# Gated attention's values in rounded products, the last attention in blocks of 128, and one gate tile evicted earlier

## The chip, the cores and the metric

One NeuronCore of a Trainium2 chip runs the whole program: two transformer blocks one behind the other, on 256 tokens of width 2048. The metric is device time in microseconds for one execution. Shorter is better. The program is one launch; its weights stream in from HBM while it runs.

## The reference

The first block is an mLSTM mixer with a convolution branch and a feed-forward part. The second block has two layers: gated linear attention (4 heads, keys of 256, values of 512) and latent attention (16 heads, 128 plain and 64 rotary dimensions). The change lies in these two layers. Cut to what it touches:

```python
# gated linear attention, per head, chunks of 64 tokens
A = einsum('bhncd,bhnsd->bhncs', q_e, k_e)      # scores, masked causally
o_intra = einsum('bhncs,bhnsv->bhncv', A, v)    # scores weight the values
...                                             # plus the state carried over chunks
o = rms_norm(o, g_onorm)
return (o * silu(gate)) @ w_out
# latent attention, per head, query blocks of 128 tokens
s = einsum('bqhd,bkhd->bhqk', qb, k) * scale    # d = 128 + 64
p = softmax(where(k_idx <= q_idx, s, min))
o = einsum('bhqk,bkhv->bqhv', p, v)
return (o * silu(gate)) @ w_out
```

The kernel writes the carried state of the gated attention as further score blocks between chunks, so that one product of a 256x256 score matrix with the values gives the head's output.

## The kernel before, in words

All tensors lie with features on the 128 partitions and the 256 tokens (T) along the free dimension; P is 128. The work on TensorE is a chain of *units*. A unit is 128x1024 weights, one DMA of 512 KB into one of four slots of `raw`. ScalarE rounds a unit into `w_hi` (type fp32r, read by TensorE in one pass), VectorE writes the remainder `w_lo = raw - w_hi`. The activations are split in the same way (`n_hi`, `n_lo`, `og_hi`, ...). Each weight tile then takes three rounded products: hi with hi, hi with lo, lo with hi (lines 673 to 675 in `feature_tile`, lines 714 to 716 in `token_tiles`). Unit u can be rounded only when TensorE is done with unit u-4 in the same slot; in the code `split(name, i, j)` at step j prepares unit j+4. Each engine's program is written out by hand, step j by step j, and each engine runs its own in order. Semaphores join them.

A head of the gated attention (`gla(i)`) has 24 units. Units 0 to 7 make queries and keys, 8 to 15 the values (512 columns, in the banks `tok`), 16 to 23 the four gate tiles. After unit 15 TensorE makes the scores (line 984, plain fp32, into `att[0]`). VectorE meanwhile scales the values into `vg` and copies the allowed part of the scores into `a_t`. After units 16 and 17 TensorE weights the values with the scores (lines 995 and 996, plain fp32: for each of four value tiles one matmul of 256 columns for the first 128 keys and one of 128 columns for the others). A plain fp32 matmul stands in the trace as two records, a rounded one as one.

At the end of a head, step j=22, VectorE makes `o_norm` (four tiles, line 2257), multiplies three of them with the gate (`product`, line 2155), and prepares w_lo of the next head's unit 2 (the unit numbered 26 from this head's start). At step 23 it evicts the last gate tile from PSUM (line 2182, tile `o_sg`), writes the low part of the third product (`low`, line 2161), the fourth product and its low part, and then w_lo of unit 27. ScalarE applies Silu to each gate tile (line 1544), rounds the products into `og_hi` (line 1548) and rounds units in between. GpSimd writes the low parts of the first two products (line 2724).

Latent attention (`mla(i)`, four heads at a time) makes logits in `scores` (lines 1146 and 1147), plain fp32: queries 0 to 127 see 128 keys, queries 128 to 255 see 256 keys. `outputs` weights the values (lines 1164 and 1165) with one matmul of 256 columns and one of 128. The first block's attention has the same kind of product in three matmuls of 128 columns (`weighted_values`, lines 820 to 822).

Of the kernel before, what the change touches and what calls it, by code (L numbers as in the profile page):

```python
# [18 lines left out]
P = 128  # L19
T = 256  # L20
# [48 lines left out]
def program(nc, x_in, stream_in, params_in, v_bias_in, gk2_in, positions_in, out):  # L69
    fp32, fp32r, i32 = mybir.dt.float32, mybir.dt.float32r, mybir.dt.int32  # L70
    ALU = mybir.AluOpType
# [24 lines left out]
    with ctx:  # L96
# [159 lines left out]
        k_l = a.place("k_l", [P, 2, T])  # L256
        a_t = a.place("a_t", [P, 2, T])
        kept = a.place("kept", [P, P])
        q_sb = a.place("q_sb", [P, 2, T])
        vg = a.place("vg", [P, 2, G_DV])  # L260
        o_sb = a.place("o_sb", [P, 4, T])
        o_sq = a.place("o_sq", [P, 4, T])

        a = Arena(y_at)
# [206 lines left out]
        gscores_ready = sem("gscores_ready")  # L471
        at_ready = sem("at_ready")
        gpv_ready = sem("gpv_ready")
        osb_ready = sem("osb_ready")
# [181 lines left out]
        def _(pe):  # L656
# [298 lines left out]
            def gla(i):  # L955
# [33 lines left out]

                pe.wait_ge(at_ready, 5 * i + 5)  # L990
                pe.wait_ge(tok_taken, FREE + 2 * count(3, "gla", i, 1))
                for v in range(4):
                    o = att[1 + v // 2][:, (v % 2) * T:(v % 2 + 1) * T]
                    vv = slice(v * P, (v + 1) * P)
                    nc.tensor.matmul(o, vg[:, 0, vv], a_t[:, 0, :], start=True, stop=False)  # L995
                    last = nc.tensor.matmul(o[:, P:T], vg[:, 1, vv], a_t[:, 1, P:T], start=False, stop=True)
                last.then_inc(gpv_ready, 1)
# [140 lines left out]
            def scores(i, n):  # L1138

                pe.wait_ge(qrope_ready, FREE + 8 * i + 4 * (n // 2 + 1))  # L1140

                pe.wait_ge(ptr_ready, FREE + 4 * i + max(n - 1, 0))
                for t, (at, width) in enumerate(((0, P), (P, T))):
                    tt = slice(t * P, (t + 1) * P)
                    o = att[n % 2][:, at:at + width]
                    nc.tensor.matmul(o, qn[:, n, tt], kn[:, n, 0:width], start=True, stop=False)  # L1146
                    last = nc.tensor.matmul(o, q_rope[:, n // 2, tt], kr_m[:, n % 2, 0:width],  # L1147
                                            start=False, stop=True)
                last.then_inc(logits_ready, 1)
# [8 lines left out]
            def outputs(i, n):  # L1158

                pe.wait_ge(aout_ready, FREE + 4 * i + 2 * (n // 2))  # L1160
                pe.wait_ge(ptr_ready, FREE + 4 * i + n + 1)
                o = att[2 + n % 2][:, 0:T]
                vv = slice(n * A_V, (n + 1) * A_V)
                nc.tensor.matmul(o, va[:, 0, vv], probs_t[:, n % 2, 0:T], start=True, stop=False)  # L1164
                nc.tensor.matmul(o[:, P:T], va[:, 1, vv], probs_t[:, n % 2, T:3 * P], start=False, stop=True)\
                    .then_inc(apv_ready, 1)
# [51 lines left out]
        def _(act):  # L1218
# [286 lines left out]
            def gla(i):  # L1505
                for j in range(24):
                    if isinstance(i, int) and j in (2, 3):
                        gate_logs(((0,), (1, 2, 3))[j - 2])
                    if j == 4:
# [9 lines left out]
                        nc.scalar.activation(e_end[:, :, :], to_end[:, :, :], ACT.Exp,  # L1519
                                             scale=1.0 / G_TAU).then_inc(decays_ready, 1)  # L1520
                    if j == 18:
                        act.wait_ge(gpv_ready, i + 1)
# [224 lines left out]
        def _(dve):  # L1747
# [401 lines left out]
            def gla(i):  # L2149
                first = isinstance(i, int)  # L2150

                def product(n):

                    dve.wait_ge(osg_ready, 4 * i + (n + 1))
                    nc.vector.tensor_tensor(o_norm[:, n, :], o_norm[:, n, :], o_sg[:, n, :],
                                            ALU.mult).then_inc(og_ready, 1)
# [7 lines left out]
                for j in range(24):  # L2164
# [7 lines left out]
                    if j in (5, 7):  # L2172
# [5 lines left out]
                            .then_inc(acc_taken[n], 1)  # L2178
                    if j in (17, 19, 21, 23):
                        n = (j - 17) // 2  # L2180
                        unit_is_done("gla", i, j)
                        nc.vector.tensor_tensor(o_sg[:, n, :], acc[n % 2][:, 0:T], rstd[:, :], ALU.mult)\
                            .then_inc(acc_taken[n % 2], 1)
                        if n == 3:
                            low(2)
                            product(3)
                            low(3).then_inc(oglo_ready_dve, 1)
                    if first and j == 2:
# [38 lines left out]
                    if j == 15:  # L2227
                        unit_is_done("gla", i, j)
                        for t in range(2):
                            nc.vector.tensor_scalar(vg[:, t, :], tok[t][:, :], rcol[:, t:t + 1], None, ALU.mult)\  # L2230
                                .then_inc(tok_taken, 1)
                    if j == 16:
# [4 lines left out]
                        for s in range(2):  # L2237
                            for p, lo, hi in ((CHUNK, 0, CHUNK), (P, CHUNK, P)):
                                at = s * P
                                nc.vector.copy_predicated(  # L2240
                                    a_t[0:p, s, at + lo:at + hi], kept[0:p, lo:hi].bitcast(i32),
                                    att[0][0:p, s * T + at + lo:s * T + at + hi]).then_inc(at_ready, 1)
                    if j == 20:

# [3 lines left out]
                    if j == 22:  # L2248
# [7 lines left out]
                        for v in range(4):  # L2256
                            chain.step(nc.vector.scalar_tensor_tensor(
                                out=o_norm[:, v, :], in0=o_sb[:, v, :], scalar=pcols("g_gla")[:, v:v + 1],
                                in1=o_rstd[:, :], op0=ALU.mult, op1=ALU.mult))
                        chain.wait()  # L2260
                        for n in range(3):
# [653 lines left out]
```

## Time and profile before

| what | value |
|---|---|
| time, median of 3 runs | 2106.05 us (2104.96 to 2106.27) |
| profiled execution, its own time | 2104.19 us |
| its span in the trace | 2102.5 us |
| TensorE (PE) busy | 2076.0 us, 99% |
| VectorE (DVE) busy | 1347.8 us, 64% |
| ScalarE (ACT) busy | 1163.7 us, 55% |
| DMA | 394.03 MB, 187 GB/s |
| mean granted TensorE clock | 0.996 |

The profiled execution took 1.7 us more than its span: that is what lies around the first and the last recorded instruction. TensorE's records overlap, since a matmul is recorded from its start to the end of its drain; what one costs is the distance from its start to the start of the next.

### The profile page before, as it was taken

Reading aid. Unit: us, or ns where it says so; the run is one execution under the profiler, and the core shown is the slowest. Engines: PE = TensorE matmul, PEld = TensorE weight load, DVE = VectorE, ACT = ScalarE, POOL = GpSimd, SP = SyncE. Lnnn points to the kernel's source line nnn. Section 1 sums busy time; section 2 is a strip of 40 time slices with the busy share of each in tenths; the row PEclk is TensorE's granted clock in tenths of the full one; section 3 lists DMA queues with packets and bytes.
Section 4 is the critical chain, followed back from the end, with each engine's and each line's share of the span. In section 5 each row is a group of like instructions: output and inputs, shape, how many; then the busy total and the mean of one; then the engine's idle time right before and its main releaser. Section 6 shows DMA issues by size and latency. Waiting matters only on the chain.

```text
span 2102.5 us, 47555 instructions
## 1 busy us (share of the span) xinstructions
PE 2076.0 (99%) x17505; PEld 2043.1 (97%) x17505; DVE 1347.8 (64%) x1787; ACT 1163.7 (55%) x1567; POOL 236.1 (11%) x278
## 2 busy tenths in 40 slices
PE   7999999999999999999999999999999999999997
PEld 7999999999999999999999999989999999999997
DVE  7875675555557777777775555566656558766644
ACT  7655455555456556565564545465545546666643
POOL 0000001100111111111111101101011210111111
PEclk9999999999999999999999999999999999999999
DMA  6555555555556555555556666655555555555453
GB/s 238 184 186 180 182 185 194 191 193 195 178 193 208 191 193 192 193 193 193 193 192 196 212 223 209 209 175 182 167 176 191 169 185 185 171 167 164 161 175 134
DMA packets 108508, 394.03 MB, mean 187 GB/s; under 512 B 12049, under 2 KB 12177, under 8 KB 108194
## 3 DMA queue, kind: packets, MB, share of 16 engines
q1 hardware_dynamic: 108288, 392.87, 56.8%
q8 instruction: 39, 0.64, 0.1%
q10 hardware_dynamic: 162, 0.36, 0.0%
q14 instruction: 19, 0.16, 0.0%
HBM read 391.09 MB, written 2.10 MB: 187 GB/s over the span
## 4 chain that ended last, share of the span: by engine, by line
PE 96%; DVE 2%; ACT 1%; DMA 1%; issue 0%; SPq 0%; DVEq 0%; ACTq 0%
PE acc L673 28%; PE acc L674 28%; PE acc L675 28%; PE tok L714 2%; PE tok L716 2%; PE tok L715 2%; DVE w_lo L1765 1%; PE att L1146 1%; DMA raw<-stream_in 1%; PE att L1147 0%; ACT w_hi L1236 0%; PE att L1164 0%; PE att L995 0%; PE att L984 0%; PE att L1154 0%
## 5 line engine op out<-in xcount | busy, mean ns | idle before, releaser
L1765 DVE TENSOR_TENSOR w_lo<-raw,w_hi 128x1024 fp32r<-128x1024 f32 x730 | 901.8, 1247 | 567.0 <-ACT w_hi L1236 563.9
L1236 ACT ACTIVATE w_hi<-raw 128x1024 fp32r<-128x1024 f32 x729 | 760.1, 1057 | 573.0 <-PE acc L675 453.1
L673 PE MATMUL acc<-n_hi,w_hi 128*128 128x256 f32 x3350 | 930.8, 278 | 0.5 <-DVE w_lo L1765 0.4
L674 PE MATMUL acc<-n_lo,w_hi 128*128 128x256 f32 x3350 | 926.7, 277 | 0.0
L675 PE MATMUL acc<-n_hi,w_lo 128*128 128x256 f32 x3350 | 926.6, 277 | 0.0
L673 PEld LDWEIGHTS acc<-n_hi,w_hi 128*128 128x128 f32 x3350 | 630.2, 188 | 2.4 <-issue 1.3
L674 PEld LDWEIGHTS acc<-n_lo,w_hi 128*128 128x128 f32 x3350 | 630.4, 188 | 0.3
L675 PEld LDWEIGHTS acc<-n_hi,w_lo 128*128 128x128 f32 x3350 | 630.2, 188 | 0.0
L673 PE MATMUL acc<-f_hi,w_hi 128*128 128x256 f32 x688 | 189.9, 276 | 0.0
L674 PE MATMUL acc<-f_lo,w_hi 128*128 128x256 f32 x688 | 189.9, 276 | 0.0
L675 PE MATMUL acc<-f_hi,w_lo 128*128 128x256 f32 x688 | 189.9, 276 | 0.0
L673 PEld LDWEIGHTS acc<-f_hi,w_hi 128*128 128x128 f32 x688 | 129.2, 188 | 0.0
L674 PEld LDWEIGHTS acc<-f_lo,w_hi 128*128 128x128 f32 x688 | 129.2, 188 | 0.0
L675 PEld LDWEIGHTS acc<-f_hi,w_lo 128*128 128x128 f32 x688 | 129.2, 188 | 0.0
L2693 POOL TENSOR_TENSOR f_lo<-f_act,f_hi 128x256 f32 x43 | 57.9, 1345 | 413.7 <-ACT f_hi L1450 413.7
L2611 POOL TENSOR_TENSOR sumsq<-sumsq,square 128x256 f32<-128x256 f32 x62 | 46.7, 753 | 417.7 <-ACT square L1245 209.5
L714 PE MATMUL tok<-w_hi,n_hi 128*128 128x256 f32 (+1 forms) x256 | 86.0, 336 | 0.4 <-DVE w_lo L1765 0.4
L716 PE MATMUL tok<-w_hi,n_lo 128*128 128x256 f32 (+1 forms) x256 | 86.0, 336 | 0.0
L715 PE MATMUL tok<-w_lo,n_hi 128*128 128x256 f32 (+1 forms) x256 | 85.9, 336 | 0.0
L673 PE MATMUL acc<-mo_hi,w_hi 128*128 128x256 f32 x256 | 72.0, 281 | 0.0
L675 PE MATMUL acc<-mo_hi,w_lo 128*128 128x256 f32 x256 | 71.9, 281 | 0.0
L674 PE MATMUL acc<-mo_lo,w_hi 128*128 128x256 f32 x256 | 71.9, 281 | 0.0
(425 smaller groups left out, 3101.5 us busy)
## 6 DMA issues: line engine op xcount, KB each, us to landing
raw<-stream_in SPq DMA_DIRECT2D x736, 512.0 KB, 4.6
x<-x_in SPq DMA_DIRECT2D x4, 512.0 KB, 7.7
key_raw<-stream_in SPq DMA_DIRECT2D x2, 1024.0 KB, 8.3
out<-x SPq DMA_DIRECT2D x8, 256.0 KB, 2.1
v_bias<-v_bias_in SPq DMA_DIRECT2D x1, 512.0 KB, 6.2
par<-params_in ACTq DMA_DIRECT2D x1, 287.0 KB, 5.0
pos_i<-positions_in SPq DMA_DIRECT2D x1, 128.0 KB, 6.1
gk<-gk_in ACTq DMA_DIRECT2D x1, 68.0 KB
```

Of the source, the lines that this page charges most:

```text
L673: nc.tensor.matmul(out, w_hi[:, s, wc], hi[:, k, :], start=first, stop=False)
L674: nc.tensor.matmul(out, w_hi[:, s, wc], lo[:, k, :], start=False, stop=False)
L675: return nc.tensor.matmul(out, w_lo[:, s, wc], hi[:, k, :], start=False, stop=last)
L714: nc.tensor.matmul(o, hi[:, k0 + k, tt], w_hi[:, s, wc], start=k == 0, stop=False)
L715: nc.tensor.matmul(o, hi[:, k0 + k, tt], w_lo[:, s, wc], start=False, stop=False)
L716: last = nc.tensor.matmul(o, lo[:, k0 + k, tt], w_hi[:, s, wc], start=False, stop=k == n_k - 1)
L1146: nc.tensor.matmul(o, qn[:, n, tt], kn[:, n, 0:width], start=True, stop=False)
L1236: nc.scalar.activation(w_hi[:, s, :], raw[:, s, :], ACT.Copy).then_inc(hi_ready, 1)
L1765: nc.vector.tensor_tensor(w_lo[:, s, :], raw[:, s, :], w_hi[:, s, :].bitcast(fp32), ALU.subtract).then_inc(lo_ready, 1)
L2611: ins = gp.tensor_tensor(sumsq[:, :], sumsq[:, :], square[:, m, :], ALU.add)
L2693: gp.tensor_tensor(f_lo[:, i, :], f_act[:, :], f_hi[:, i, :].bitcast(fp32), ALU.subtract)\
```

## The change

There are three parts. Line numbers of the diff's new side are not those of the profile.

1. The gated attention's weighting. `vg` becomes `vg_hi` (ScalarE, from `tok`, scaled by a column) and `vg_lo` (VectorE, the remainder); `a_t` becomes `a_hi` (ScalarE) and `a_lo` (VectorE). TensorE weights with three rounded products in place of one plain one.
2. In the latent attention, matmuls of 256 columns are cut into two of 128.
3. The eviction of the last gate tile moves from step 23 to step 22, ahead of the products.

```diff
@@ tiles @@
-        a_t = a.place("a_t", [P, 2, T])
+        a_t = Arena(normed_at).place("a_t", [P, 2, T])
-        vg = a.place("vg", [P, 2, G_DV])
+        vg_hi = a.place("vg_hi", [P, 2, G_DV], fp32r)
+        vg_lo = a.place("vg_lo", [P, 2, G_DV], fp32r)
+        a_hi = Arena(square_at).place("a_hi", [P, 2, T], fp32r)
+        a_lo = Arena(normed_at + 8 * T).place("a_lo", [P, 2, T], fp32r)
@@ TensorE, gla @@
-                pe.wait_ge(at_ready, 5 * i + 5)
+                pe.wait_ge(alo_ready, i + 1)
...
-                    nc.tensor.matmul(o, vg[:, 0, vv], a_t[:, 0, :], start=True, stop=False)
-                    last = nc.tensor.matmul(o[:, P:T], vg[:, 1, vv], a_t[:, 1, P:T], start=False, stop=True)
+                    nc.tensor.matmul(o, vg_hi[:, 0, vv], a_hi[:, 0, :], start=True, stop=False)
+                    nc.tensor.matmul(o, vg_hi[:, 0, vv], a_lo[:, 0, :], start=False, stop=False)
+                    nc.tensor.matmul(o, vg_lo[:, 0, vv], a_hi[:, 0, :], start=False, stop=False)
+                    nc.tensor.matmul(o[:, P:T], vg_hi[:, 1, vv], a_hi[:, 1, P:T], start=False, stop=False)
+                    nc.tensor.matmul(o[:, P:T], vg_hi[:, 1, vv], a_lo[:, 1, P:T], start=False, stop=False)
+                    last = nc.tensor.matmul(o[:, P:T], vg_lo[:, 1, vv], a_hi[:, 1, P:T], start=False, stop=True)
@@ TensorE, mla scores and outputs @@
-                for t, (at, width) in enumerate(((0, P), (P, T))):
+                for b, (t, k) in enumerate(((0, 0), (1, 0), (1, 1))):
...
-                nc.tensor.matmul(o, va[:, 0, vv], probs_t[:, n % 2, 0:T], start=True, stop=False)
+                nc.tensor.matmul(o[:, 0:P], va[:, 0, vv], probs_t[:, n % 2, 0:P], start=True, stop=True)
+                nc.tensor.matmul(o[:, P:T], va[:, 0, vv], probs_t[:, n % 2, P:T], start=True, stop=False)
@@ ScalarE, gla @@
+                    if j == 15:
+                        unit_is_done("gla", i, j)
+                        act.wait_ge(rcol_ready, 1)
+                        for t in range(2):
+                            nc.scalar.activation(vg_hi[:, t, :], tok[t][:, :], ACT.Identity,
+                                                 scale=rcol[:, t:t + 1]).then_inc(vghi_ready, 1)
+                    if j == 16:
+                        act.wait_ge(at_ready, 5 * i + 5)
+                        nc.scalar.activation(a_hi[:, :, :], a_t[:, :, :], ACT.Copy).then_inc(ahi_ready, 1)
@@ VectorE, gla @@
-                    if j in (17, 19, 21, 23):
-                        n = (j - 17) // 2
-                        unit_is_done("gla", i, j)
-                        nc.vector.tensor_tensor(o_sg[:, n, :], acc[n % 2][:, 0:T], rstd[:, :], ALU.mult)\
-                            .then_inc(acc_taken[n % 2], 1)
-                        if n == 3:
-                            low(2)
-                            product(3)
-                            low(3).then_inc(oglo_ready_dve, 1)
+                    if j in (17, 19, 21):
+                        gate_scaled(j)
+                    if j == 23:
+                        low(2)
+                        product(3)
+                        low(3).then_inc(oglo_ready_dve, 1)
...
-                            nc.vector.tensor_scalar(vg[:, t, :], tok[t][:, :], rcol[:, t:t + 1], None, ALU.mult)\
+                            dve.wait_ge(vghi_ready, 2 * i + t + 1)
+                            nc.vector.scalar_tensor_tensor(
+                                out=vg_lo[:, t, :], in0=tok[t][:, :], scalar=rcol[:, t:t + 1],
+                                in1=vg_hi[:, t, :].bitcast(fp32), op0=ALU.mult, op1=ALU.subtract)\
                                 .then_inc(tok_taken, 1)
...
+                        dve.wait_ge(ahi_ready, i + 1)
+                        nc.vector.tensor_tensor(a_lo[:, :, :], a_t[:, :, :], a_hi[:, :, :].bitcast(fp32),
+                                                ALU.subtract).then_inc(alo_ready, 1)
...
                             chain.step(nc.vector.scalar_tensor_tensor(
                                 out=o_norm[:, v, :], in0=o_sb[:, v, :], scalar=pcols("g_gla")[:, v:v + 1],
                                 in1=o_rstd[:, :], op0=ALU.mult, op1=ALU.mult))
+                        gate_scaled(23)
                         chain.wait()
                         for n in range(3):
                             product(n)
```

`gate_scaled(j)` holds the four lines that stood under `if j in (17, 19, 21, 23)`: the wait for unit j and the eviction into `o_sg`.

On VectorE, at the end of the first head, the order before is this, from the reciprocal of the norm to the w_lo of unit 27:

```order
L2251 RECIPROCAL o_rstd<-o_std 128x256
L2257 SCALAR_TENSOR_TENSOR o_norm<-o_sb,par,o_rstd 128x256 x4
L2155 TENSOR_TENSOR o_norm<-o_norm,o_sg 128x256 x3
L1765 TENSOR_TENSOR w_lo<-raw,w_hi 128x1024
L2182 TENSOR_TENSOR o_sg<-acc,rstd 128x256
L2161 TENSOR_TENSOR og_lo<-o_norm,og_hi 128x256
L2155 TENSOR_TENSOR o_norm<-o_norm,o_sg 128x256
L2161 TENSOR_TENSOR og_lo<-o_norm,og_hi 128x256
L1765 TENSOR_TENSOR w_lo<-raw,w_hi 128x1024
```

On VectorE at the same place of the changed kernel, with its own line numbers:

```order
L2282 RECIPROCAL o_rstd<-o_std 128x256
L2288 SCALAR_TENSOR_TENSOR o_norm<-o_sb,par,o_rstd 128x256 x4
L2177 TENSOR_TENSOR o_sg<-acc,rstd 128x256
L2183 TENSOR_TENSOR o_norm<-o_norm,o_sg 128x256 x3
L1786 TENSOR_TENSOR w_lo<-raw,w_hi 128x1024
L2189 TENSOR_TENSOR og_lo<-o_norm,og_hi 128x256
L2183 TENSOR_TENSOR o_norm<-o_norm,o_sg 128x256
L2189 TENSOR_TENSOR og_lo<-o_norm,og_hi 128x256
L1786 TENSOR_TENSOR w_lo<-raw,w_hi 128x1024
```

The eviction of `o_sg` has moved ahead of the three products and of the w_lo of unit 26; the number of instructions is the same.

On TensorE, the first head's whole weighting before (the numbers behind names are the program's own):

```order
L995 MATMUL att1<-a_t_131,vg_134 128x256
L996 MATMUL att1<-a_t_131,vg_134 128x128
L995 MATMUL att1<-a_t_131,vg_134 128x256
L996 MATMUL att1<-a_t_131,vg_134 128x128
L995 MATMUL att2<-a_t_131,vg_134 128x256
L996 MATMUL att2<-a_t_131,vg_134 128x128
L995 MATMUL att2<-a_t_131,vg_134 128x256
L996 MATMUL att2<-a_t_131,vg_134 128x128
```

On TensorE at the same place of the changed kernel, the first of the four value tiles:

```order
L1001 MATMUL att1<-a_hi_136,vg_hi_134 128x256
L1002 MATMUL att1<-a_lo_137,vg_hi_134 128x256
L1003 MATMUL att1<-a_hi_136,vg_lo_135 128x256
L1004 MATMUL att1<-a_hi_136,vg_hi_134 128x128
L1005 MATMUL att1<-a_lo_137,vg_hi_134 128x128
L1006 MATMUL att1<-a_hi_136,vg_lo_135 128x128
```

Each value tile now takes six rounded matmuls, three of 256 columns and three of 128, where two plain ones stood; a head has 24 where it had 8.

## Rows read from the trace of the kernel before

**Rows 1.** The page: busy time, share of the span and instructions of each engine.

```profile
PE 2076.0 (99%) x17505; PEld 2043.1 (97%) x17505; DVE 1347.8 (64%) x1787; ACT 1163.7 (55%) x1567; POOL 236.1 (11%) x278
```

**Rows 2.** TensorE's waits: line, releaser, us in total, times, longest.

```profile
PE att L765 <- DVE w_hi L1759: 8.7, 1, 8.7
...
PE tok L714 <- DVE w_lo L1765: 0.4, 1, 0.4
```

**Rows 3.** Timeline of TensorE at the first head's weighting: start us, us, instruction, xcount.

```profile
1413.25 0.28 PE L673 MATMUL acc<-n_hi,w_hi 128*128 128x256 f32 x1
...
1414.27 0.59 PE L995 MATMUL att<-a_t,vg 128*128 128x256 f32 x2
...
1414.92 0.60 PE L995 MATMUL att<-a_t,vg 128*128 128x256 f32 x2
...
1417.01 0.28 PE L674 MATMUL acc<-n_lo,w_hi 128*128 128x256 f32 x1
```

**Rows 4.** Timeline of weight loads (PEld) behind the gated layer's output.

```profile
1734.88 0.19 PEld L732 LDWEIGHTS att<-ones_r,zeros_r 128*128 128x128 f32 x1
1734.99 0.52 PEld L737 LDWEIGHTS att<-ones,sumsq 128*128 128x128 f32 x4
```

**Rows 5.** Timeline of TensorE, the first block's weighting in 128 columns.

```profile
64.69 0.38 PE L820 MATMUL att<-weighted,vm 128*128 128x128 f32 x2
...
66.02 0.60 PE L823 MATMUL att<-weighted,ones 128*128 128x256 f32 x2
```

**Rows 6.** Timeline of TensorE, latent attention: two heads' outputs, then one head's scores.

```profile
1829.03 0.59 PE L1164 MATMUL att<-probs_t,va 128*128 128x256 f32 x2
...
1830.34 0.39 PE L1146 MATMUL att<-kn,qn 128*128 128x128 f32 x2
...
1831.65 0.39 PE L1146 MATMUL att<-kn,qn 128*128 128x128 f32 x2
```

**Rows 7.** Timeline of VectorE and ScalarE, first head, scores to weighting.

```profile
1407.11 1.41 DVE L2230 TENSOR_SCALAR vg<-tok,rcol 128x512 f32<-128x512 f32 x2 [0.33 <-PE tok L716]
...
1409.77 0.60 DVE L2240 COPY_PREDICATED a_t<-kept,att 64x64 f32<-64x64 int32 x4
...
1417.22 1.07 ACT L1526 ACTIVATE o_sb<-att 128x512 f32<-128x512 f32 x2
```

**Rows 8.** Timeline of VectorE, end of the second head.

```profile
1503.34 1.67 DVE L2257 SCALAR_TENSOR_TENSOR o_norm<-o_sb,par,o_rstd 128x256 f32<-128x256 f32 x4
1505.13 1.10 DVE L2155 TENSOR_TENSOR o_norm<-o_norm,o_sg 128x256 f32<-128x256 f32 x3
1506.15 1.22 DVE L1765 TENSOR_TENSOR w_lo<-raw,w_hi 128x1024 fp32r<-128x1024 f32 x1
1507.29 0.41 DVE L2182 TENSOR_TENSOR o_sg<-acc,rstd 128x256 f32<-128x256 f32 x1
1507.62 1.18 DVE L2161 TENSOR_TENSOR og_lo<-o_norm,og_hi 128x256 f32 x1
...
1509.84 0.42 DVE L2161 TENSOR_TENSOR og_lo<-o_norm,og_hi 128x256 f32 x1 [0.70 <-ACT og_hi L1548]
1510.66 1.23 DVE L1765 TENSOR_TENSOR w_lo<-raw,w_hi 128x1024 fp32r<-128x1024 f32 x1 [0.40 <-ACT w_hi L1236]
```

**Rows 9.** Timeline of GpSimd and ScalarE, the same place.

```profile
1506.63 1.89 POOL L2724 TENSOR_TENSOR og_lo<-o_norm,og_hi 128x512 f32 x1 [14.96 <-ACT og_hi L1548]
...
1506.79 1.28 ACT L1544 ACT_TABLE_LOAD   x1
1508.09 0.42 ACT L1544 ACTIVATE o_sg<-o_sg 128x256 f32<-128x256 f32 x1
```

**Rows 10.** Timeline of TensorE, the same place.

```profile
1511.78 0.28 PE L675 MATMUL acc<-n_hi,w_lo 128*128 128x256 f32 x1
...
1512.17 0.28 PE L674 MATMUL acc<-n_lo,w_hi 128*128 128x256 f32 x1
```

**Rows 11.** Busy time by stretch: us, PE, PEld, DVE, ACT, POOL, granted clock, DMA.

```profile
1739.00:1743.00 4.00, 3.48 (x18) 3.52 (x19) 3.96 (x8) 1.79 (x4) 0.00 (x0) 0.57 0.11 45
```

More of the change, by code:

```diff
@@ L472, in program @@
         at_ready = sem("at_ready")
+        vghi_ready = sem("vghi_ready")
+        ahi_ready = sem("ahi_ready")
+        alo_ready = sem("alo_ready")
         gpv_ready = sem("gpv_ready")
@@ L1142, in scores @@
                 pe.wait_ge(ptr_ready, FREE + 4 * i + max(n - 1, 0))
-                for t, (at, width) in enumerate(((0, P), (P, T))):
+                for b, (t, k) in enumerate(((0, 0), (1, 0), (1, 1))):
                     tt = slice(t * P, (t + 1) * P)
-                    o = att[n % 2][:, at:at + width]
-                    nc.tensor.matmul(o, qn[:, n, tt], kn[:, n, 0:width], start=True, stop=False)
-                    last = nc.tensor.matmul(o, q_rope[:, n // 2, tt], kr_m[:, n % 2, 0:width],
+                    kk = slice(k * P, (k + 1) * P)
+                    o = att[n % 2][:, b * P:(b + 1) * P]
+                    nc.tensor.matmul(o, qn[:, n, tt], kn[:, n, kk], start=True, stop=False)
+                    last = nc.tensor.matmul(o, q_rope[:, n // 2, tt], kr_m[:, n % 2, kk],
                                             start=False, stop=True)
@@ L2150, in gla, with gate_scaled @@
                 first = isinstance(i, int)
+                def gate_scaled(j):
+                    n = (j - 17) // 2
+                    unit_is_done("gla", i, j)
+                    nc.vector.tensor_tensor(o_sg[:, n, :], acc[n % 2][:, 0:T], rstd[:, :], ALU.mult)\
+                        .then_inc(acc_taken[n % 2], 1)
                 def product(n):
```

## The prediction, made before the changed kernel was run

> **What bounds the kernel now.** I read the page first. TensorE is busy for 2076.0 of 2102.5 us [rows 1]: only a shorter stream of matmuls, or fewer of its stalls, can shorten the kernel by much. The list of its waits comes second. It has eight entries, 8.7 us for the longest, at the program's start, and 0.4 us for the shortest [rows 2]; none of the eight lies in a line that the change edits. So the change is worth what it does to TensorE's stream, plus stalls too small for that list. The third view is the timeline, read by distances between starts. A rounded matmul of 256 columns steps by 0.113 us: nine steps from 1413.25 to 1414.27 [rows 3].
>
> **Part 1: weighting in rounded products.** Before, one head's weighting runs from 1414.27 to 1417.01, and this includes one rounded step of the next tile [rows 3]: 2.74 - 0.11 = 2.63 us. One of the four value tiles takes 0.65 us (1414.27 to 1414.92). Afterwards a head takes twelve rounded matmuls of 256 columns, 12 x 0.113 = 1.36 us, and twelve of 128 columns. The trace has no rounded matmul of 128 columns, so I bound its step. From below: behind the gated layer's output stands a rounded matmul that moves only two columns, and the weight load after its own begins 0.11 us later (1734.88 to 1734.99); the four plain loads behind it, each followed by one moving column, take 0.52 us in all, 0.19 of it the last load, so 0.11 each [rows 4]. A 128x128 load of four-byte weights therefore occupies its port for 0.11 us, however few columns move, and every matmul brings its own load (17505 of each [rows 1]). From above: a plain matmul of 128 columns costs 0.22 us, six of them in 1.33 us in the first block's attention (64.69 to 66.02) [rows 5], as two records of 0.111 us each. A rounded matmul is one record with one load like these, so I take 0.111 us. The head then takes 1.36 + 12 x 0.111 = 2.69 us, 0.06 more than before; four heads: +0.25 us. Three rounded passes save nothing over four plain ones, since the narrow half pays for loading instead of moving.
>
> The Trainium skill has another price, in "TensorE: Matmul & The Clock Gate", section "Back-to-back issue gap": N / 2.4 + 2.5 ns from one isolated matmul to the next, which is 56 ns at 128 columns, and 81 ns for a sustained stream of loads and matmuls of that width. By the first an estimate of this part is -2.4 us for four heads, by the second -1.2, where the rows give +0.25. The 0.11 us between two four-byte loads [rows 4], with next to no columns moved, speaks against both figures here; the first is the second rival below.
>
> The operands cost work elsewhere. ScalarE gets two evictions of 128x512 and one copy of that size per head; its nearest row, two evictions of 128x512, takes 1.07 us, so about 0.55 each [rows 7]. VectorE's two operations on `tok` stay two, of 0.7 us now (1.41 for both), and wait for ScalarE's; `a_lo` is one more of at most 0.75 us. On the path: the scores' end lets `a_t` be written by 1410.37 (1409.77 + 0.60) [rows 7]. The new `vg_hi` ahead of `vg_lo` delays VectorE by some 0.6 us, then come `a_hi`, 0.6, and `a_lo`, 0.7: about 1412.3, and TensorE wants them at 1414.27. Two units of gate tiles, TensorE's work from the scores to there, hide all this with 1.9 us to spare. Behind ScalarE's new waits stand the roundings of units 19 and 20, which TensorE wants only after the weighting. I set 0; without the cover it would be about 2 us a head.
>
> **Part 2: blocks of 128.** The columns stay the same: a head's logits move 768 before and after, its outputs 384. Only the step changes. Two heads' outputs take 1.31 us (1829.03 to 1830.34), one head's scores 1.31 us (1830.34 to 1831.65) [rows 6]. Each of the two becomes six plain matmuls of 128 columns, which take 1.33 us [rows 5]: +0.02 us for two heads' outputs, +0.02 for one head's scores. Sixteen heads: 16 x (0.01 + 0.02) = +0.5 us. The mechanism is that of part 1: a block of 128 columns is held by its load, a block of 256 by its columns.
>
> **Part 3: the eviction.** At the second head's end VectorE starts the four `o_norm` operations from 1503.34 at 0.40 apart, so a fifth could start at 1504.94; the first product starts at 1505.13, since it waits for the last result [rows 8]. The moved eviction fills that hole; it occupies VectorE for 0.33 us (1507.29 to 1507.62). The products then start at 1505.27, 0.14 us later. Unit 23 is done by then: TensorE came to unit 27 at 1511.89 (below), and units 24 to 26, each 24 x 0.113 us, put the end of unit 23 at 1503.7. What follows is a chain: products, `og_hi` on ScalarE, GpSimd's low part (1506.63, 1.89 us), ScalarE's table load (1506.79) and Silu (1508.09, 0.42) [rows 9]. VectorE itself reaches `low(2)` 0.19 us earlier. But before, this operation took 1.18 us and ended 0.28 after GpSimd's, where the same operation a moment later, with GpSimd idle, took 0.42 [rows 8, 9]. I read that as waiting for GpSimd, which now ends 0.14 later. So the fourth product, its rounding, and the w_lo of unit 27 all come 0.14 later. That w_lo ended at 1511.89 (1510.66 + 1.23), just when TensorE came to it: from 1511.78 to 1512.17 two steps took 0.39 us instead of 0.23, a stall of 0.16 us [rows 8, 10]. This stall grows to 0.30 at the ends of the second and third head: +0.3 us. Bounds: if `low(2)` does not wait for GpSimd, the stall vanishes, -0.3; if all four head ends lose 0.3, +1.2.
>
> **Sum.** +0.25 + 0.5 + 0.3 = +1.05 us. The profiled execution's 2104.19 us (span 2102.5 and 1.7 around it) becomes 2105.2; the median of the runs shown stands 1.86 us above the profiled one, so it becomes 2106.05 + 1.05 = 2107.1 us. A difference of 0.2%, 4.2 us, is about what a measurement can tell from no change; I forecast no change.
>
> **The rivals.**
> - *Slower: narrow rounded matmuls at the plain price.* If a rounded matmul of 128 columns takes as many passes as a plain one, each costs 0.22 us [rows 5]: a head takes 1.36 + 2.64 = 4.00 us, +1.37, four heads +5.5. With +0.8 from parts 2 and 3: 2112.4 us, +0.30%. For it: no row shows a rounded matmul between 2 and 256 columns. Against it: two moving columns stepped by 0.11 [rows 4], though so few columns would hide extra passes. It decides from a step of 0.18 us: 4 x (1.36 + 12 x 0.18 - 2.63) + 0.8 = 4.4. Chance 0.14.
> - *Less: the load hides.* If a narrow rounded matmul costs half of a wide one, 0.057 us, a head takes 2.04 us, -0.59; four heads -2.35, with +0.8: 2104.5 us, -0.07%. Against it speak the loads of 0.11 us [rows 4]. Chance 0.10.
> - *The hand-off at the head's end breaks*, or the operands of part 1 come late: a few tenths to 1 us more a head, 2108 to 2111. Chance 0.04.
> - *Something faster by over 4 us.* The one place I see outside the edits: behind the gated layer the granted clock falls to 0.57 on average over 4.00 us (1739 to 1743) [rows 11], part of it at the lower of the two levels, 1.2 GHz, after TensorE sat idle for the norm. If the later arrival spares that, 1.7 us return at most; if it doubles, 1.7 are lost. Even with the second rival that gives 2102.8, -0.15%. Chance of more: 0.04, for what I do not see.
>
> **How the numbers follow.** The forecast has 0.68; its own range is 2105 to 2109.5, from part 3's bounds and the 1.7 us of the clock. The range 2104.0 to 2110.0 adds the second rival and the smaller of the hand-off's losses; it leaves out the first rival and the tails, under 2 in 10. Slower by over 0.2%: 0.14 for the first rival and 0.03 for the hand-off. Faster: 0.04. Same: the remaining 0.79.
>
> **What would show it.** Right: in the changed trace the narrow rounded matmuls start 0.11 us apart, one head's weighting takes 2.69 us; a latent head's scores take 1.33; the two-step gap at the end of the second and third head is near 0.53 us; TensorE does not wait for `a_lo`. Wrong: a narrow step of 0.2 us (first rival) or 0.06 (second), a gap ahead of the weighting, or `low(2)` at 0.42 us with no stall at the head's end.

## The result, and the profile after

| kernel | median, lowest to highest | ratio to before, 95% interval |
|---|---|---|
| before | 2105.72 us (2104.87 to 2107.10, 8 runs) | |
| changed | 2099.32 us (2097.11 to 2102.06, 8 runs) | 0.9971 [0.9961, 0.9981] |

The change saves 6.4 us. The forecast was no change, from a sum of +1.05 us. The profiled execution of the changed kernel took 2099.60 us, its span 2097.8. (Lines 673, 674 and 675, the three rounded products of a tile, are 679, 680 and 681 in the changed kernel.) The page, busy time of TensorE, against [rows 1]:

```profile
PE 2071.6 (99%) x17633; PEld 2041.8 (97%) x17633; DVE 1347.7 (64%) x1791; ACT 1170.5 (56%) x1579; POOL 237.8 (11%) x278
```

128 matmul records more, and 4.4 us less busy time. First the places that the prediction priced. The first head's weighting in the timeline of TensorE, against [rows 3] (start us, us, instruction, count):

```profile
1414.60 0.28 PE L1001 MATMUL att<-a_hi,vg_hi 128*128 128x256 f32 x1
...
1414.95 0.22 PE L1004 MATMUL att<-a_hi,vg_hi 128*128 128x128 f32 x1
1415.02 0.28 PE L1005 MATMUL att<-a_lo,vg_hi 128*128 128x128 f32 x1
1415.13 0.27 PE L1006 MATMUL att<-a_hi,vg_lo 128*128 128x128 f32 x1
1415.24 0.33 PE L1001 MATMUL att<-a_hi,vg_hi 128*128 128x256 f32 x1
1415.41 0.28 PE L1002 MATMUL att<-a_lo,vg_hi 128*128 128x256 f32 x1
...
1417.30 0.34 PE L679 MATMUL acc<-n_hi,w_hi 128*128 128x256 f32 x1
1417.47 0.28 PE L680 MATMUL acc<-n_lo,w_hi 128*128 128x256 f32 x1
```

From the first product to the second step of the next tile is 2.87 us (1414.60 to 1417.47); [rows 3] had 2.74 for the same stretch. A narrow step is 0.11 us, except the first behind a wide one (0.07, 1414.95 to 1415.02), and the wide step behind a narrow one is 0.17. Two latent heads' outputs, then one head's scores, against [rows 6]:

```profile
1830.07 0.38 PE L1175 MATMUL att<-probs_t,va 128*128 128x128 f32 x2
...
1831.41 0.39 PE L1157 MATMUL att<-kn,qn 128*128 128x128 f32 x2
...
1832.75 0.39 PE L1157 MATMUL att<-kn,qn 128*128 128x128 f32 x2
```

1.34 us each, where [rows 6] show 1.31. So every edited place costs a little more. The saving lies in places that the change doesn't touch. Busy time by stretch of before, then of the changed kernel (us, PE, PEld, DVE, ACT, POOL, granted clock, DMA): one stretch between two attention groups, and 70 us of the last output stage.

```profile
1850.00:1860.00 10.00, 10.00 (x87) 10.00 (x87) 9.14 (x12) 5.80 (x7) 1.39 (x2) 1.00 0.65 202
2010.00:2080.00 70.00, 70.00 (x597) 70.00 (x596) 28.32 (x24) 33.15 (x51) 9.60 (x13) 1.00 0.54 177
```

```profile
1850.00:1860.00 10.00, 10.00 (x91) 10.00 (x90) 8.56 (x13) 6.66 (x8) 1.43 (x2) 1.00 0.55 169
2010.00:2080.00 70.00, 70.00 (x620) 70.00 (x619) 30.70 (x26) 33.69 (x51) 9.14 (x13) 1.00 0.52 172
```

Both rows show TensorE busy throughout at a granted clock of 1.00 (2.4 GHz), with the same 256-column rounded products, and yet 597 of them against 620. A record lasts 0.28 us, so the count covers 70.28 us: 117.7 ns a step before, 113.4 after. How such a stretch begins, in the timeline of before and then of the changed kernel:

```profile
1998.96 0.38 PE L1165 MATMUL att<-probs_t,va 128*128 128x128 f32 x2
1999.10 0.36 PE L673 MATMUL acc<-mo_hi,w_hi 128*128 128x256 f32 x1
1999.30 0.28 PE L674 MATMUL acc<-mo_lo,w_hi 128*128 128x256 f32 x1
1999.41 0.28 PE L675 MATMUL acc<-mo_hi,w_lo 128*128 128x256 f32 x1
1999.53 0.28 PE L673 MATMUL acc<-mo_hi,w_hi 128*128 128x256 f32 x1
...
2089.28 0.28 PE L673 MATMUL acc<-mo_hi,w_hi 128*128 128x256 f32 x1
```

```profile
1997.73 0.39 PE L1177 MATMUL att<-probs_t,va 128*128 128x128 f32 x2
1997.88 0.37 PE L679 MATMUL acc<-mo_hi,w_hi 128*128 128x256 f32 x1
1998.08 0.28 PE L680 MATMUL acc<-mo_lo,w_hi 128*128 128x256 f32 x1
1998.20 0.28 PE L681 MATMUL acc<-mo_hi,w_lo 128*128 128x256 f32 x1
1998.31 0.28 PE L679 MATMUL acc<-mo_hi,w_hi 128*128 128x256 f32 x1
...
2084.67 0.28 PE L679 MATMUL acc<-mo_hi,w_hi 128*128 128x256 f32 x1
```

The stage starts 1.2 us earlier and reaches the same step 4.6 us earlier: 90.18 us before (1999.10 to 2089.28), 86.79 after. There are two **paces** of the rounded stream, 113.3 and 117.8 ns a step, and a stretch holds the one it began with. By the distances between starts, summed over all stretches of at least twelve of `feature_tile`'s rounded steps, the time above 113.33 ns a step is 11.75 us before and 5.57 after. Such a sum moves by up to 0.3 us with where a stretch is taken to end, so their difference is 5.7 to 6.2 us. That is more than the span lost (2102.5 - 2097.8 = 4.7); without it the changed span would be 1.0 to 1.5 us longer.

### The profile page after: what moved, and what is told of

Read it like the earlier page. It is cut to its first block, busy times and chain, and to the rows that moved or that the text cites. A ratio compares the mean times of both kernels' runs of the same rounds, so it can differ in the third digit from the quotient of the medians.

```text
span 2097.8 us, 47844 instructions
## 1 busy us (share of the span) xinstructions
PE 2071.6 (99%) x17633; PEld 2041.8 (97%) x17633; DVE 1347.7 (64%) x1791; ACT 1170.5 (56%) x1579; POOL 237.8 (11%) x278
## 4 chain that ended last, share of the span: by engine, by line
PE 97%; DVE 2%; ACT 0%; DMA 0%; issue 0%; SPq 0%; ACTq 0%; DVEq 0%
PE acc L679 28%; PE acc L681 28%; PE acc L680 28%; PE tok L720 3%; PE tok L722 2%; PE tok L721 2%; DVE w_lo L1786 1%; PE att L1157 1%; PE att L1158 1%; DMA raw<-stream_in 0%; PE att L990 0%; PE att L1165 0%; DVE squares_all L2419 0%; ACT w_hi L1248 0%; PE att L807 0%
## 5 line engine op out<-in xcount | busy, mean ns | idle before, releaser
L679 PE MATMUL acc<-og_hi,w_hi 128*128 128x256 f32 x256 | 71.9, 281 | 0.0
L681 PE MATMUL acc<-og_hi,w_lo 128*128 128x256 f32 x256 | 71.8, 281 | 0.0
L680 PE MATMUL acc<-og_lo,w_hi 128*128 128x256 f32 x256 | 71.8, 281 | 0.0
```

The costliest lines, as they stand in the source:

```text
L679: nc.tensor.matmul(out, w_hi[:, s, wc], hi[:, k, :], start=first, stop=False)
L680: nc.tensor.matmul(out, w_hi[:, s, wc], lo[:, k, :], start=False, stop=False)
L681: return nc.tensor.matmul(out, w_lo[:, s, wc], hi[:, k, :], start=False, stop=last)
```

## The experiments

Theories, as the expectations name them. **P**: the paces; part 2 leaves no plain 256-column block in the latent attention, and such a block set the slow pace. **R**: rounding saves time (part 1). **C**: blocks of 128 columns are cheaper in themselves. In the table, "excess" is the sum just explained, from the profiled execution. The ratio goes by the means, and each run was timed beside the kernel before, whose medians there were 2104.8 to 2105.5 us.

| run | median, lowest to highest (runs) | ratio to before | span | excess |
|---|---|---|---|---|
| p1_only | 2105.50 (2102.90 to 2107.67, 11) | 1.0001 [0.9992, 1.0010] | 2101.3 | 8.25 |
| p2_only | 2099.27 (2095.95 to 2100.10, 6) | 0.9969 [0.9957, 0.9981] | 2097.3 | 4.64 |
| p3_only | 2102.78 (2101.64 to 2106.40, 11) | 0.9993 [0.9984, 1.0002] | 2100.9 | 9.24 |
| last_output | 2105.09 (2103.32 to 2106.67, 11) | 1.0000 [0.9991, 1.0009] | 2104.3 | 11.69 |
| p2_outputs | 2107.09 (2099.72 to 2109.76, 12) | 0.9997 [0.9986, 1.0008] | 2105.8 | 13.60 |
| p2_scores | 2105.67 (2101.62 to 2108.21, 11) | 0.9995 [0.9987, 1.0004] | 2106.5 | 11.30 |
| pad_after | 2101.99 (2101.13 to 2105.58, 11) | 0.9984 [0.9975, 0.9993] | 2099.7 | 5.48 |
| one_block | 2102.13 (2098.71 to 2104.05, 11) | 0.9983 [0.9974, 0.9992] | 2100.3 | 8.29 |
| p2_reset | 2100.36 (2095.99 to 2102.16, 6) | 0.9966 [0.9954, 0.9978] | 2099.6 | 5.73 |
| after_reset | 2099.27 (2098.03 to 2103.19, 7) | 0.9970 [0.9959, 0.9982] | 2097.5 | 3.35 |
| p2_swap | 2096.43 (2095.91 to 2097.23, 5) | 0.9961 [0.9947, 0.9975] | 2094.7 | 1.61 |
| p2_swap_t | 2099.73 (2097.36 to 2100.43, 8) | 0.9975 [0.9965, 0.9986] | 2097.5 | 5.85 |
| before_swap | 2100.30 (2098.86 to 2103.70, 11) | 0.9979 [0.9970, 0.9988] | 2098.8 | 5.85 |

Span less excess lies between 2091.6 and 2095.2 in all thirteen, and the excess between 1.6 and 13.6: the paces carry most of what differs.

**Each part alone.** p1_only has the weighting and its operands of the diff, p2_only the scores and outputs, p3_only the moved `gate_scaled`.

> Before with part 1 alone (rounded weighting in the gated attention). Theory P (pace): the stream of rounded 256-column matmuls runs at one of two paces, 113.3 or 117.8 ns a step, and the plain matmuls ahead of a stretch decide which; the changed kernel gains because the blocks of 128 in latent attention let the stretches behind them run at 113.3. Part 1 alone then only pays for itself: a head's weighting 2.87 us instead of 2.74 counted to the second rounded step behind it, four heads, +0.5 us; the stretches behind the latent heads' outputs stay at 117.8. About 2106.2. Rival R (rounding): three rounded passes save TensorE time over four plain ones and this is the gain: 2099 to 2101.

> Before with part 2 alone (blocks of 128 in latent attention). Theory P: behind the last outputs 767 steps, behind three other heads' groups 119 each, behind the value tiles 3 x 48 and behind the transposes 3 x 47 steps change from 117.8 to 113.3 ns: 1409 x 4.45 ns = -6.3 us, and the blocks themselves cost +0.5: about 2099.9. Rival R (the gain is part 1's): the blocks cost +0.5 and nothing else moves: 2106.2.

> Before with part 3 alone (gate tile evicted ahead of the products). Theory P: the stalls at the heads' ends change by some tenths of a us, and with them where the slower pace begins in the gated layer's output (before: 5.5 us later than in a stall at the unit 27); together within 0.5 us of before. A theory in which the eviction shortens the end of each gated head gives -1 us or more.

The last stage in part 1 alone, then in part 2 alone:

```profile
2010.00:2080.00 70.00, 70.00 (x597) 70.00 (x596) 29.12 (x25) 33.81 (x51) 9.60 (x13) 1.00 0.51 173
```

```profile
1660.00:1730.00 70.00, 70.00 (x597) 70.00 (x596) 34.19 (x39) 32.02 (x50) 8.84 (x12) 1.00 0.57 187
2010.00:2080.00 70.00, 70.00 (x620) 70.00 (x619) 30.69 (x26) 33.67 (x53) 9.22 (x13) 1.00 0.51 170
```

R falls: rounding alone saves nothing. With the moved eviction alone the median lies 2.4 us below that of before, where at most 0.5 was expected, but the ratio's interval takes in no change. A gain clear of the noise comes with part 2 alone, and there with the pace behind the blocks (x620), while in the changed kernel the blocks themselves got dearer (1.34 us for 1.31), which speaks against C.

The other traces show that this is not the luck of two profiled executions. In all seven with the latent attention uncut (before, p1_only, p3_only, one_block, before_swap, map_before, map_reset) each of the last three groups has the same three slow stretches, and the last stage begins slow. In all seven with part 2 whole (the changed kernel, p2_only, pad_after, p2_reset, after_reset, p2_swap, p2_swap_t) the stretches of all four groups are fast, and so is the last stage, except in pad_after, which puts blocks ahead of it. All seven came into the groups at the fast pace; what cut blocks do behind a slow one, none of the seven shows.

The first attention's output stage (1660 to 1730) is at the slow pace in p2_only. Its pace is picked where TensorE hesitates (a step of 0.17 us at 1648.73 before), with no plain product at the place. Without parts 1 and 3 it is slow in all twelve traces, up to the idle blocks where a run puts some there; with one or both of them it is fast in four of five. That could have lowered the median of p3_only; it is not shown.

**Where the pace comes from.** last_output splits the outputs of the fourth head of each group only, p2_outputs all outputs, p2_scores all scores.

```
+ nc.tensor.matmul(o[:, 0:P], va[:, 0, vv], probs_t[:, n % 2, 0:P], start=True, stop=True)
+ nc.tensor.matmul(o[:, P:T], va[:, 0, vv], probs_t[:, n % 2, P:T], start=True, stop=False)
```

> Before, with only the last of each four heads' outputs cut into blocks of 128: four matmuls in the whole program are cut, scores and the other outputs stay at 256. Theory P: the end of the plain block decides, so the 767 steps behind the last outputs and the 3 x 119 behind the others run at 113.3: 1124 x 4.45 ns = -5.0 us, about 2100.8. Rival C (columns: each block of 128 is itself cheaper than half of one of 256): 4 of the 48 cut matmuls, at most a twelfth of the gain, 2105.2 or more.

> Before with only the outputs of the last attention in 128 columns (scores as before). Each output's 256-column block becomes two of 128; the blocks themselves cost at most 0.1 us over 16 heads. Theory P (pace: the 256-column plain block ahead of a rounded stretch decides at which of two paces, 113.3 or 117.8 ns a step, the stretch runs, and 128-column blocks carry the pace through): behind the heads' outputs nothing sets the slow pace any more; the 767 steps of the last stage run at 113.3 in the trace if the pace behind the last scores is the fast one, as it was before (1992.54, 113.5). Then about 2105.3 - 3.4 - 1.6 (three stretches of 119 steps) = 2100.3, range 2099 to 2102.5. Rival C (128 columns are cheaper in themselves, on scores and outputs alike): the outputs hold 32 of the 64 split pairs, so half of the gain, about 2102.3, with the rounded steps unchanged at 117.8 in the last stage. If neither: 2105.3.

> Before with only the scores of the last attention in 128 columns (outputs as before). Theory P: the outputs' 256-column blocks still set the slow pace ahead of the last stage (767 steps at 117.8), and the scores no longer set the fast one behind the first two outputs, so the two stretches of 47 behind scores and transposes go slow as well in four groups: 8 x 47 x 4.4 ns = 1.6 us, plus about 0.4 us for the blocks: about 2107.2, range 2105.3 to 2108. Rival C (128 columns cheaper in themselves): faster by half of the gain, about 2102.3.

In last_output the expectation missed. The last stage stayed slow (x596 in the same 70 us): the last plain block alone does not decide, as if 128-column blocks behind a 256-column one had carried the pace on. In p2_outputs it missed too. The profiled execution (2107.56 us) shows the slow pace from 1818.8 on through every stretch of the latent attention to the end:

```profile
1850.00:1860.00 10.00, 10.00 (x87) 10.00 (x86) 8.38 (x11) 6.10 (x9) 1.50 (x3) 1.00 0.51 150
2010.00:2080.00 70.00, 70.00 (x596) 70.00 (x596) 30.29 (x26) 32.75 (x50) 8.88 (x12) 1.00 0.54 180
```

Its twelve times fall into two groups, 2099.7 to 2100.7 (five) and 2106.8 to 2109.8 (seven), with nothing between. A pace that is picked once, ahead of the groups, and then carried to the end would do that: some 1880 steps follow, x 4.45 ns = 8.4 us. No execution of the lower group was profiled, so this is argued, not shown. In p2_scores the last stage is slow, as expected, but the stretches behind the second pair of scores stayed fast although those were split, so "128 columns keep the pace, 256 set it" is too simple.

**Blocks added, nothing taken away.** These blocks multiply a tile of ones with ones or with the cosine table, into a free part of PSUM that nothing reads. pad_after puts four (256, 128, 256, 128 columns) ahead of the changed kernel's last stage, one_block a single one of 128 columns behind the first tile of before's last stage.

```
+ plain_blocks((T, P, T, P))
...
+ feature_tile("mlaout", 0, 0, 1, 0, mo_hi, mo_lo, ready=((molo_ready, 1),))
+ plain_block(P)
...
```

> The changed kernel with four plain blocks that do no useful work (256, 128, 256, 128 columns, the widths that the last two outputs had before) put between the last head's outputs and the first step of the last stage; they add some 1.3 us of TensorE's time (two outputs took 2 x 0.65 us). Theory P: they set the slow pace and the 767 steps run at 117.8 ns: 1.3 + 3.4 = 4.7 us more than the changed kernel, about 2104, range 2102.5 to 2105. Rivals R and C (the saving lies in the rounding or in the narrower blocks themselves): only the 1.3 us are added, about 2100.6, and the steps behind stay at 113.3.

> The kernel before with one addition: a plain 128-column product that does no useful work between the first and the second of the last stage's 16 tiles. Work is added and nothing is taken away. Theory P: the tile ahead of it runs at 117.8 ns, and in the run with the lists a single block of 128 columns was twice followed by 113.5 ns; so the other 15 tiles (719 steps) run at about 113.4: 0.3 - 719 x 0.00445 = 2.9 us less, about 2102.4, range 2101.5 to 2104. Rivals R and C (what was saved is rounding, or the width of the blocks): 0.3 us more, 2105.6, and the steps stay at 117.8.

pad_after, the four blocks in the timeline, then the last stage by stretch:

```profile
1995.05 1.47 PE L938 MATMUL tok<-cosine,ones 128*128 128x256 f32 x8
1996.28 0.36 PE L679 MATMUL acc<-mo_hi,w_hi 128*128 128x256 f32 x1
1996.48 0.28 PE L680 MATMUL acc<-mo_lo,w_hi 128*128 128x256 f32 x1
1996.60 0.28 PE L681 MATMUL acc<-mo_hi,w_lo 128*128 128x256 f32 x1
```

```profile
1660.00:1730.00 70.00, 70.00 (x620) 70.00 (x620) 35.52 (x41) 33.84 (x52) 9.64 (x13) 1.00 0.60 197
2010.00:2080.00 70.00, 70.00 (x597) 70.00 (x596) 30.29 (x26) 32.27 (x49) 8.86 (x12) 1.00 0.51 167
```

The blocks took 1.23 us and the stage behind them fell to the slow pace, as P says. The time rose by less than P expected, 2.7 us over the changed kernel's of another set of runs, and lies between P's forecast (2104) and that of the rivals (2100.6); in this execution the first attention's output stage happened to be fast (x620), where the changed kernel's profiled one is slow there (x597). one_block, the timeline at the block and the stage behind it:

```profile
2005.60 0.38 PE L922 MATMUL tok<-cosine,ones 128*128 128x128 f32 x2
2005.73 0.36 PE L673 MATMUL acc<-mo_hi,w_hi 128*128 128x256 f32 x1
```

```profile
2010.00:2080.00 70.00, 70.00 (x620) 70.00 (x620) 29.76 (x26) 34.41 (x52) 9.61 (x13) 1.00 0.54 179
```

Adding a block that does nothing made the kernel before 3.4 us faster (0.9983): the pace is a cause by itself, and neither the rounding nor the cutting of the kernel's own blocks is needed for it.

**Lists of blocks.** The last stage of before, unrolled, with another list of idle blocks ahead of each of its 16 tiles (P is 128, T 256 columns).

```
+ for i in range(KT // 2):
      for m in range(2):
+         plain_blocks(kinds[2 * i + m])
          ...
```

`kinds` holds the sixteen lists.

> Before, with a different list of plain blocks of 128 (P) and 256 (T) columns that do no useful work ahead of each of the last stage's 16 tiles: none, P, PP, PPP, T, T, TP, TPTP, TT, PPPP, TTT, PT, TP, PPPPPP, TTTT, P. Read by the trace alone: the pace of the 48 steps behind each. Theory P: each tile runs wholly at 113.3 or wholly at 117.8 ns, P blocks keep the pace of the tile ahead, lists with a T change it in at least one place. Rivals R and C: the pace is one and the same in all 16 tiles. The time itself tells nothing (some 8 us of blocks are added).

> The kernel before with other lists of plain blocks ahead of the last stage's 16 tiles: none, P, PP, P, PP, P, PP, TP, PP, TP, PP, PT, PP, T, PP, T (P is 128, T 256 columns), read by the trace alone. If the list of blocks alone decides the pace behind it, then each PP tile runs at 117.8 and each P, TP and PT tile at 113.5, as in the run before, and both T tiles at one and the same. If the pace ahead has a say too, the T tiles show 113.5 out of 117.8 as once before. If neither (the pace is set by something that the list does not tell), the P tiles differ among themselves.

Mean distance between the starts of each tile's products, without the first step behind the blocks: every tile is at 113.4 to 113.8 ns (f) or at 117.8 (s).

| | 1 | 2 | 3 | 4 | 5 | 6 | 7 | 8 | 9 | 10 | 11 | 12 | 13 | 14 | 15 | 16 |
|---|---|---|---|---|---|---|---|---|---|---|---|---|---|---|---|---|
| map_before | none | P | PP | PPP | T | T | TP | TPTP | TT | PPPP | TTT | PT | TP | P x6 | T x4 | P |
| pace | s | f | s | s | f | s | f | f | f | s | s | f | f | s | f | f |
| map_reset | none | P | PP | P | PP | P | PP | TP | PP | TP | PP | PT | PP | T | PP | T |
| pace | s | f | s | s | f | f | s | s | f | f | s | s | f | s | f | s |

The pace is picked at a break, and neither the list alone nor the list with the pace ahead settles it: P out of the slow pace gave f twice and s once, so that 128 columns keep the pace is not so here. Two lists did the same each time: PP swapped the pace (8 of 8), T too (4 of 4).

Up to 1400 us TensorE has the same work in all 17 profiled kernels, which shows what repeats. From 34 to 1354 us, where TensorE never stands idle, every stretch has the same pace in all 17 (slow ones of 47 and three times 94 steps, all others fast). But the first hundred steps or so from 18 us on, behind the waits at the program's start, are slow in four and fast in thirteen. So breaks made of products gave the same pace every time, and those waits did not.

**Setting the pace on purpose.** The same blocks behind the second tile of the first attention's output stage: one of 128 (p2_reset on part 2 alone, after_reset on the changed kernel), two of 128 (p2_swap), one of 256 (p2_swap_t). before_swap is the kernel before with two of 128 there and behind the first tile of the last stage.

```
+ plain_block(P)
+ plain_block(P)
  with pe.Fori(1, KT // 2) as i:
      for m in range(2):
          feature_tile("glaout", i, 2 * m, m, 0, og_hi, og_lo)
```

> Part 2 alone, and one plain 128-column product that does no useful work behind the second tile of the first attention's output stage, ahead of its other 14 tiles (672 steps). In the trace of part 2 alone these steps ran at 117.8 ns. Theory P: they run at 113.4 in this one: 0.3 - 672 x 0.00445 = 2.7 us less than part 2 alone, about 2096.6, range 2095.5 to 2099. Rivals R and C: 0.3 us more than part 2 alone, 2099.6.

> The changed kernel with the same product at the same place. Its runs lie between 2097.1 and 2102.1, and the output stage's 672 steps ran at 117.8 in the profiled one. Theory P: they run at 113.4 in all, so the upper runs go: about 2097.5, range 2096 to 2099, with a spread of some 2 us in place of 5. Rivals R and C: 0.3 us more, 2099.6, with the same spread.

> Part 2 alone, and two plain 128-column products that do no useful work behind the second tile of the first attention's output stage, ahead of its other 14 tiles (672 steps). The two tiles ahead ran at 117.8 ns in the trace of part 2 alone. If two such blocks swap the pace wherever they stand: the 672 steps run at the pace that the steps ahead did not have, so at 113.4 where those ran at 117.8, and the time is 0.5 - 672 x 0.00445 = 2.5 us less than part 2 alone: about 2096.8, range 2095.5 to 2099. If the swap held in the last stage only, the steps stay at 117.8 and the time is about 2099.8.

> As the run before, with one plain product of 256 columns in place of the two of 128. By the swap the same: the 672 steps at the pace that the steps ahead did not have, about 2096.8, range 2095.5 to 2099; if the swap held in the last stage only, about 2099.8 and steps at 117.8.

> The kernel before with two plain 128-column products that do no useful work at each of two places: behind the second tile of the first attention's output stage and behind the first tile of the last stage. Theory P with the swap: both stages ran at 117.8 in before, so 672 and 719 steps go to 113.4: 2 x 0.5 - 1391 x 0.00445 = 5.2 us less, about 2100.3, range 2099 to 2103. If the swap holds in the last stage only: 2.2 us less, 2103.3. Rivals R and C (what was saved lies in the edits themselves): 1 us more, 2106.5.

The single block missed in p2_reset: the 671 steps behind it stayed at 117.8 in the profiled execution (2101.38 us; two of the other five times, 2096.0 and 2096.4, lie where P had them). In after_reset they were fast, but so were those ahead of it, and the times are no better. Two blocks did what was expected; p2_swap, timeline and stretches:

```profile
1656.74 0.60 PE L922 MATMUL tok<-cosine,ones 128*128 128x128 f32 x4
1657.10 0.37 PE L673 MATMUL acc<-og_hi,w_hi 128*128 128x256 f32 x1
1657.31 0.28 PE L674 MATMUL acc<-og_lo,w_hi 128*128 128x256 f32 x1
```

```profile
1660.00:1730.00 70.00, 70.00 (x620) 70.00 (x619) 35.05 (x40) 33.65 (x52) 9.63 (x13) 1.00 0.59 194
2010.00:2080.00 70.00, 70.00 (x620) 70.00 (x619) 28.33 (x24) 34.00 (x52) 9.62 (x13) 1.00 0.50 165
```

Ahead of the two blocks the stage ran at 117.8 ns (59 steps), behind them at 113.34 (671). p2_swap is the fastest kernel of this study, 2096.4 us, and its five times lie within 1.3 us. It was not timed beside the changed kernel, and the two ratios' intervals overlap. before_swap, with none of the change in it, gives back 4.5 of the 6.4 us that the change gave, both stages fast. One block of 256 did not swap the pace here (p2_swap_t, 671 steps at 117.78), so that rule held in the last stage only. Of before_swap, the two stages:

```profile
1660.00:1730.00 70.00, 70.00 (x620) 70.00 (x619) 35.68 (x40) 33.23 (x52) 9.54 (x13) 1.00 0.59 194
2010.00:2080.00 70.00, 70.00 (x620) 70.00 (x619) 30.69 (x26) 34.38 (x52) 9.62 (x13) 1.00 0.52 174
```

## Why the prediction was wrong

The step that failed is in part 2: "The columns stay the same [...] Only the step changes", and with it the way the durations were read, nine steps of 0.113 us at one place [rows 3] taken for the price of that product everywhere. Before's own trace held the other price: 597 products in 70 us. I priced the blocks and left the 256-column steps behind them as they were. They changed pace: the 767 steps of the last stage (-3.4 us) and in each of the last three groups one stretch of 119 and two of about 47 (213 steps x 4.45 ns = -0.95 us a group) make up 6.2 us; the other stretches differ both ways and about cancel, and two of them lie ahead of every edit.

- *Part 1's step of 0.11 us* came out, and the four value tiles took 2.70 us (1414.60 to 1417.30; forecast 2.69). The term was too small all the same (2.87 against 2.74, to the second step of the next tile): 0.13 us a head, not 0.06, since the first step of the next tile, a wide one behind a narrow one, took 0.17 where I put 0.113. The Trainium skill ("TensorE: Matmul & The Clock Gate", section "Back-to-back issue gap") has 81 ns for a sustained stream of pairs of a load and a product of 128 columns. The trace does not agree: four-byte pairs stepped by 0.11 us, and the measurement decides. Both rivals on the narrow step fall with it, the 0.2 us and the 0.06.
- *Part 2's blocks* cost nearly what was forecast: 1.34 us for two heads' outputs and for one head's scores (1.33 forecast). Over sixteen heads that is +0.7 us, not +0.5.
- *Part 3* rested on `low(2)` waiting for GpSimd in the new order as well. That step failed too, with little effect. VectorE and GpSimd at the second head's end, against [rows 8, 9], then TensorE:

```profile
1506.95 1.22 DVE L1786 TENSOR_TENSOR w_lo<-raw,w_hi 128x1024 fp32r<-128x1024 f32 x1
1508.09 0.42 DVE L2189 TENSOR_TENSOR og_lo<-o_norm,og_hi 128x256 f32 x1
1509.34 0.60 DVE L2183 TENSOR_TENSOR o_norm<-o_norm,o_sg 128x256 f32<-128x256 f32 x1 [0.83 <-ACT o_sg L1565]
...
1511.47 1.23 DVE L1786 TENSOR_TENSOR w_lo<-raw,w_hi 128x1024 fp32r<-128x1024 f32 x1 [0.40 <-ACT w_hi L1248]
```

```profile
1507.44 2.22 POOL L2756 TENSOR_TENSOR og_lo<-o_norm,og_hi 128x512 f32 x1 [15.10 <-ACT og_hi L1569]
```

```profile
1512.56 0.28 PE L681 MATMUL acc<-n_hi,w_lo 128*128 128x256 f32 x1
...
1512.97 0.28 PE L680 MATMUL acc<-n_lo,w_hi 128*128 128x256 f32 x1
```

`low(2)` took 0.42 us while GpSimd was still at its part until 1509.66, so here it does not wait for it. But GpSimd's part took 2.22 us, 0.33 longer. At all four heads the four kernels with part 3 have 0.42 us for `low(2)` and 2.2 to 2.3 for GpSimd, the other thirteen 1.18 and 1.9 to 2.0. This fits two engines that take turns. Before, GpSimd's part ended 1.15 us after VectorE's w_lo (1507.37 to 1508.52), with the eviction and `low(2)` behind that w_lo; now it ended 1.15 us after `low(2)` (1508.51 to 1509.66), which follows the w_lo at once. So the prediction may have read the trace before rightly, and the moved eviction itself turned the order round. That part 3 alone makes both durations change is shown by p3_only; that the two engines take turns is argued. The stall did not vanish either, as the prediction's bound for this case had it: the fourth product (1509.34) came behind ScalarE's Silu and took 0.60 us for 0.41. TensorE's two steps took 0.41 us, 0.02 more than in [rows 10], not 0.53: the stall grew by 0.02, not by 0.14.
- *The range and the chances.* The sum of the priced terms, +1.05 us, stands beside some +1.3 in the edited places of the two traces: 0.52 in part 1, 0.72 in part 2, 0.05 in part 3. That it came so near is in part luck, as two terms were too small (+0.25 and +0.5) and the third too large (+0.3). But 0.04 for anything faster by over 4 us rested on one place, the clock behind the gated layer [rows 11]. The prediction had no rival for the speed of the products that were not edited, and those fill nearly all of the span.

What stays open is which property of a break picks the pace, and so why the uncut latent attention leads to the slow pace in three stretches of a group and in the last stage, and the cut one in none.

## What to carry to other kernels

On an engine that is 99% busy, measure the step of the commonest instruction in every stage, not at one place: count the matmuls in equal stretches (597 against 620 in 70 us at the same clock), and a difference of 4% that no wait list shows stands there. An edit that changes what stands just ahead of a long stretch of equal products can change all of it, so give that a term and a rival. And where a time falls with no edited place to show for it, add an idle block instead of taking one away: that separates the edit from its neighbourhood.

## What was not expected of the hardware

A stream of rounded 256-column products, each with its own load, ran at 113.3 or at 117.8 ns a step at the same granted clock of 1.00. It held the slow pace over as many as 767 steps and the fast one over some 6200 (652 to 1353 us), and changed only where other products or a hesitation stood in between. From 34 to 1354 us, where TensorE did not wait, 17 executions showed the same paces; behind the waits at the start they did not. In the slow stretch a record lasts 281 ns, in the fast one 276. Two plain products of 128 columns swapped the pace in all eleven places tried (seven from slow to fast), at a cost of about 0.5 us.
